# Seven block products for the up-projection of a gated conv FFN

**Profile.** One profiled execution on the slowest core, in us unless ns is written; L12 is line 12 of the kernel. 1 busy time (PEld: TensorE's weight loads), 2 busy tenths in 40 slices (PEclk: granted clock), 3 DMA queues, 4 the chain that ended last, 5 costly groups with the idle time before them and its releaser, 6 DMA issues.

```text
span 2482.0 us, 33701 instructions
## 1 busy us (share of the span) xinstructions
PE 2444.4 (98%) x12862; PEld 2096.6 (84%) x12862; DVE 1142.9 (46%) x2139; ACT 797.4 (32%) x1641; POOL 1115.2 (45%) x1469
## 2 busy tenths in 40 slices
PE   7999999999999999999999999999999999999997
PEld 6888888888888888888888888888888888888887
DVE  6623466235653367455767625676311343300235
ACT  5212443224432354335433124433233322211222
POOL 3145520464116530365424495666566344333443
PEclk9999999999999999999999999999999999999999
DMA  3132111321122211224445434244434212222512
GB/s 133 54 103 90 60 34 39 105 87 50 35 73 84 80 45 31 87 86 139 133 147 178 128 123 150 92 145 145 148 123 152 93 62 93 67 81 79 181 62 77
DMA packets 127225, 240.38 MB, mean 97 GB/s; under 512 B 10568, under 2 KB 67496, under 8 KB 127064
## 3 DMA queue, kind: packets, MB, share of 16 engines
q1 hardware_dynamic: 85112, 205.83, 24.5%
q10 hardware_dynamic: 41952, 32.40, 4.7%
HBM read 187.50 MB, written 50.60 MB: 96 GB/s over the span
## 4 chain that ended last, share of the span: by engine, by line
PE 94%; DVE 3%; ACT 1%; issue 1%; DVEq 1%; POOL 1%; DMA 0%; POOLq 0%; ACTq 0%
PE ps L2201 24%; PE ps L2203 24%; PE ps L2202 24%; PE ps L2247 3%; PE ps L2249 3%; PE ps L2248 3%; PE ps L2427 2%; PE ps L2337 2%; PE ps L2352 2%; PE ps L2447 2%; PE ps L2329 1%; PE ps L2460 1%; PE ps L2461 1%; PE ps L2319 1%; DVE small L1822 0%
## 5 line engine op out<-in xcount | busy, mean ns | idle before, releaser
L1007 POOL TENSOR_TENSOR unit_l<-unit_raw,unit_h 128x256 fp32r<-128x256 f32 x544 | 461.6, 882 | 475.2 <-ACT unit_h L1047 475.2
L2201 PE MATMUL ps<-ht_h,unit_h 128*128 128x512 f32 (+1 forms) x1408 | 508.2, 361 | 0.3 <-issue 0.3
L2203 PE MATMUL ps<-ht_h,unit_l 128*128 128x512 f32 (+1 forms) x1408 | 498.3, 354 | 0.0
L2202 PE MATMUL ps<-ht_l,unit_h 128*128 128x512 f32 (+1 forms) x1408 | 498.2, 354 | 0.0
L2201 PE MATMUL ps<-h_h,unit_h 128*128 128x512 f32 (+1 forms) x1056 | 378.0, 358 | 0.0
L2202 PE MATMUL ps<-h_l,unit_h 128*128 128x512 f32 (+1 forms) x1056 | 377.5, 357 | 0.0
L2203 PE MATMUL ps<-h_h,unit_l 128*128 128x512 f32 (+1 forms) x1056 | 377.0, 357 | 0.0
L879 POOL TENSOR_TENSOR unit_h<-unit_raw,colt 128x256 fp32r<-128x256 f32 x320 | 200.9, 658 | 345.8 <-DMA unit_raw<-w 345.4
L2203 PEld LDWEIGHTS ps<-ht_h,unit_l 128*128 128x128 f32 x1408 | 266.0, 189 | 37.2
L2201 PEld LDWEIGHTS ps<-ht_h,unit_h 128*128 128x128 f32 x1408 | 266.3, 189 | 36.3 <-issue 0.7
L2202 PEld LDWEIGHTS ps<-ht_l,unit_h 128*128 128x128 f32 x1408 | 266.3, 189 | 35.9 <-issue 0.5
(11 more groups left out here) (282 smaller groups left out, 4176.1 us busy)
## 6 DMA issues: line engine op xcount, KB each, us to landing
unit_raw<-w SPq DMA_DIRECT2D x229, 512.0 KB, 3.4
bw<-exponent_rows_scratch ACTq DMA_DIRECT2D x40, 256.0 KB, 3.7
gate_scratch<-g_st SPq DMA_DIRECT2D x28, 256.0 KB, 3.5
ym_scratch<-y_st ACTq DMA_DIRECT2D x40, 128.0 KB, 1.9
ya_scratch<-ya_st ACTq DMA_DIRECT2D x40, 128.0 KB, 2.5
zo_scratch<-o_st SPq DMA_DIRECT2D x34, 128.0 KB, 1.7
xs<-xt SPq DMA_DIRECT2D x2, 2048.0 KB, 14.9
gw<-gate_scratch SPq DMA_DIRECT2D x16, 256.0 KB, 3.1
```

The lines of the kernel that those rows point to most:

```text
L1007: last = nc.gpsimd.tensor_tensor(unit_l[:, slot, k:k + 2], unit_raw[:, slot, k:k + 2], unit_h[:, slot, k:k + 2].bitcast(F32), ALU.subtract)
L2201: mm(out_ap, wh, hi(k + k_first), start=first and k == 0, stop=False)
L2202: mm(out_ap, wh, lo(k + k_first), start=False, stop=False)
L2203: ins = mm(out_ap, wl, hi(k + k_first), start=False, stop=last and k == kts - 1)
```

**Old kernel.**

| | before |
|---|---|
| median of three runs | 2482.47 us |
| span of the profiled execution | 2482.0 us |
| TensorE busy | 2444.4 us (98%) |
| TensorE weight loads | 2096.6 us (84%) |
| VectorE / ScalarE / GpSimd busy | 1142.9 / 797.4 / 1115.2 us |
| HBM read / written | 187.50 / 50.60 MB |
| granted TensorE clock, mean | 0.998 |

**Reference program.**

```python
def mlstm_and_attention(x): ...            # unchanged: merged (T, 1024) from both branches

def encoder_layer(x, ...):
    ...
    x = x + rmsnorm(merged @ w_out, post_mix_norm)        # 1024 x 1024
    h2 = rmsnorm(x, pre_ffn_norm)
    a, gate = jnp.split(h2 @ w_ffn_up, 2, axis=-1)        # 1024 x (2 * 2816)
    a = centred_depthwise_conv(a, ffn_conv_w, ffn_conv_b) # 3 taps along the tokens
    f = jax.nn.gelu(a, approximate=True) * gate
    x = x + rmsnorm(f @ w_ffn_down, post_ffn_norm)        # 2816 x 1024
    return x

# y_prompt: 256 tokens, y_sample: 1024 tokens, the same parameters for both
```

**Modification.** The up-projection of one tile pair (128 columns of `a` and 128 of the gate) is a block product: weights A11 and A12 (first and second half of the inputs, for `a`), A21 and A22 (for the gate), activations B11, B12, B21, B22 (input half by token side). It is computed by Strassen's method in Winograd's form, with seven products of four input blocks instead of eight. S1 = A21 + A22, S2 = S1 - A11, S3 = A11 - A21 and S4 = A12 - S2 are made by VectorE for each tile pair, then split into high and low parts; the sums T1 to T4 of the activations are made once for each chunk. P1 to P7 are added in PSUM and by VectorE. The chunks are 640 and 644 tokens wide, each in two sides of 320 or 322. Five tile pairs of the first chunk are done by the ordinary product ahead of this (the second chunk isn't ready by then). Then come 22 items, 17 for both chunks and 5 for the second alone. Each f goes to DRAM and comes back for the down-projection, which now follows the whole up-projection, in three token groups of 400, 440 and 440. Four weight slots are used in place of five in this part.

```diff
@@ -37,10 +37,10 @@
 FT = FF // P
 EPS = 1e-6
 FORGET_BIAS = 3.0
-W0, W1 = 512, 770
-ROW = 800
-F0, F1 = 511, 769
+W0, W1 = 640, 644
+SIDE = (W0 // 2, W1 // 2)
 T1 = T - W1
+F0, F1 = W0 - 1, T - W0 + 1
 BIG = 1e30
...
+FRONT = 5
+ITEMS = FT
+BOTH = FT - FRONT
+RING = 4
+GROUPS_DOWN = [(0, 400), (400, 840), (840, T)]
+U_ITEM, U_DOWN = 2 * FRONT, 2 * FRONT + 2 * ITEMS
+U_END = U_DOWN + 9 * KT
+K_LAST = 16
+PRODUCTS = ["P1", "P6", "P5", "P2", "P7", "P3", "P4"]
+BLOCK_OF = {"P1": "A11", "P6": "S2", "P5": "S1", "P2": "A12", "P7": "S3", "P3": "S4", "P4": "A22"}
+SIDE_OF = {"P1": "B11", "P6": "T2", "P5": "T1", "P2": "B21", "P7": "T3", "P3": "B22", "P4": "T4"}
+BANK_OF = {"P1": 0, "P2": 0, "P6": 2, "P7": 2, "P5": 4, "P3": 4, "P4": 6}
+BLOCKS = ["A11", "S1", "S3", "A22", "S2", "A12", "S4"]
+PART = {"B11": (0, 8), "B21": (1, 3), "B22": (2, 13), "T1": (4, 9), "T2": (5, 11), "T3": (6, 12), "T4": (7, 10)}
...
-WCH = [[(0, W0)], [(0, W0), (W0, W1)]]
-LAST_CH = [(0, 256), (256, 512), (512, W1)]
+WCH = [[(0, SIDE[0]), (SIDE[0], W0)], [(0, SIDE[1]), (SIDE[1], W1)]]
+LAST_CH = [(0, 224), (224, 440)]
+F_PAIRS_TAIL = {1: (0, 1), 2: (2, 3, 4), 3: (5, 6, 7), 4: (8, 9, 10)}
+F_PAIRS = [{2: (0, 1), 3: (2, 3), 4: (4, 5), 5: (6, 7), 6: (8, 9), 7: (10,)},
+           {4: (0, 1, 2), 5: (3, 4, 5), 6: (6, 7, 8), 7: (9, 10)}]
...
+def item_tile(i):
+    return FRONT + i if i < BOTH else i - BOTH
+def item_chunks(i):
+    return (0, 1) if i < BOTH else (1,)
+def product_done(i, name, c):
+    cs = item_chunks(i)
+    return 7 * sum(len(item_chunks(n)) for n in range(i)) + PRODUCTS.index(name) * len(cs) + cs.index(c) + 1
+def item_act(i, step, c):
+    cs = item_chunks(i)
+    return 3 * sum(len(item_chunks(n)) for n in range(i)) + step * len(cs) + cs.index(c) + 1
+def item_dve(i, step, c):
+    cs = item_chunks(i)
+    return 4 * sum(len(item_chunks(n)) for n in range(i)) + step * len(cs) + cs.index(c) + 1
...
+def ffn_slot(j):
+    return (j + 3) % RING
...
+    def block_of(i, name):
+        a, g = ffn_slot(U_ITEM + 2 * i), ffn_slot(U_ITEM + 2 * i + 1)
+        if name in ("S1", "S2", "S4"):
+            n = ("S1", "S2", "S4").index(name)
+            return x_h[n][:], x_l[n][:], x_raw[n][:]
+        slot, k = {"A11": (a, 0), "A12": (a, 4), "S3": (g, 0), "A22": (g, 4)}[name]
+        return unit_h[:, slot, k:k + 4], unit_l[:, slot, k:k + 4], unit_raw[:, slot, k:k + 4]
...
+            def load_ffn(j):
+                slot = ffn_slot(j)
+                before = j - RING
+                if before < 0:
+                    sp.wait_ge(s_used, out_used(B_OUT[1] + (3, 5, 6, 7)[j]))
+                elif U_ITEM <= before < U_DOWN:
+                    i = (before - U_ITEM) // 2
+                    sp.wait_ge(g_done, product_done(i, ("P2", "P4")[before % 2], item_chunks(i)[-1]))
+                else:
+                    sp.wait_ge(s_used, ffn_used(before))
+                sp.dma_start(unit_raw[:, slot], w[ffn_dram(j):ffn_dram(j) + 1]
+                             .rearrange("o p (k c) -> (o p) k c", c=P)).then_inc(s_unit[slot], 16)
...
+            def load_f(g, q):
+                t0, t1 = (0, 8, 16, FT)[q:q + 2]
+                a, b = GROUPS_DOWN[g]
+                sp.dma_start(f_raw[g][:, t0:t1, 1], f_d[t0:t1, :, a:b].rearrange("k p t -> p k t")).then_inc(s_fl[q], 16)
...
+            for i in range(ITEMS):
+                if i:
+                    store_f(i - 1)
+                if i == BOTH:
+                    sp.wait_ge(s_f[0], stored(0, BOTH - 1))
+                    sp.wait_ge(s_f[1], stored(1, -1))
+                    for q in range(3):
+                        load_f(0, q)
+                load_ffn(U_ITEM + 2 * i + RING)
+                load_ffn(U_ITEM + 2 * i + RING + 1)
+            store_f(ITEMS - 1)
+            for d in range(RING, 9 * KT):
+                if d == 25:
+                    sp.wait_ge(s_used, ffn_used(U_DOWN + down_unit(0, 7, 0)))
+                    sp.wait_ge(s_x1, 16 * KT)
+                    load_xo(0)
+                if d == 49:
+                    sp.wait_ge(s_used, ffn_used(U_DOWN + down_unit(1, 7, 0)))
+                    load_xo(1)
+                load_ffn(U_DOWN + d)
+                if d == RING:
+                    sp.wait_ge(s_f[1], stored(1, ITEMS - 1))
+                    for q in range(3):
+                        load_f(1, q)
+                if d == 34:
+                    store_y(0)
+                    for q in range(3):
+                        load_f(2, q)
+                if d == 52:
+                    sp.wait_ge(s_used, ffn_used(U_DOWN + down_unit(1, 7, 2)))
+                    load_xo(2)
+                if d == 56:
+                    store_y(1)
...
+            def item_lo(i):
+                for n, name in enumerate(BLOCKS):
+                    if n == 0:
+                        pool.wait_ge(w_sum, 4 * i + 3)
+                    if name == "S2":
+                        pool.wait_ge(w_sum, 4 * i + 4)
+                    pool.wait_ge(w_hi, 7 * i + n + 1)
+                    hi, lo, raw = block_of(i, name)
+                    for k in range(0, 4, 2):
+                        last = nc.gpsimd.tensor_tensor(lo[:, k:k + 2], raw[:, k:k + 2], hi[:, k:k + 2].bitcast(F32),
+                                                       ALU.subtract)
+                    last.then_inc(w_lo, 1)
...
+            def block_sums(i):
+                for j in (U_ITEM + 2 * i, U_ITEM + 2 * i + 1):
+                    dve.wait_ge(s_unit[ffn_slot(j)], ffn_landed(j))
+                if i:
+                    dve.wait_ge(g_done, product_done(i - 1, "P5", item_chunks(i - 1)[-1]))
+                else:
+                    dve.wait_ge(fr_b12, 1)
+                a11, a22 = block_of(i, "A11")[2], block_of(i, "A22")[2]
+                a21 = block_of(i, "S3")[2]
+                V.tensor_tensor(x_raw[0][:], a21, a22, ALU.add).then_inc(w_sum, 1)
+                dve.drain()
+                V.tensor_tensor(x_raw[1][:], x_raw[0][:], a11, ALU.subtract).then_inc(w_sum, 1)
+                V.tensor_tensor(a21, a11, a21, ALU.subtract).then_inc(w_sum, 1)
+            def last_block_sum(i):
+                if i:
+                    dve.wait_ge(g_done, product_done(i - 1, "P3", item_chunks(i - 1)[-1]))
+                dve.drain()
+                V.tensor_tensor(x_raw[2][:], block_of(i, "A12")[2], x_raw[1][:], ALU.subtract).then_inc(w_sum, 1)
...
+            front_taps(0)
+            dve.wait_ge(n_rs, 3)
+            dve.wait_ge(s_xr, 32)
+            residual(1, 0)
+            residual(1, 1)
+            front_f(0)
+            residual(1, 2)
+            add_square(1, 1, 1)
+            residual(1, 3)
+            add_square(1, 1, 2)
+            front_taps(1)
+            residual(1, 4)
+            add_square(1, 1, 3)
+            residual(1, 5)
+            front_f(1)
+            add_square(1, 1, 4)
+            residual(1, 6)
+            add_square(1, 1, 5)
+            residual(1, 7)
+            front_taps(2)
+            add_square(1, 1, 6)
+            add_square(1, 1, 7)
+            front_f(2)
+            dve.wait_ge(n_rs, 4)
+            for k in range(4):
+                h2_value(1, k)
+            front_taps(3)
+            for k in range(4, KT):
+                h2_value(1, k)
+            front_f(3)
+            second_lo("B11", 0)
+            side_sum(1, "T1")
+            second_lo("B22", 1)
+            side_sum(1, "T3")
+            side_sum(1, "T2")
+            second_lo("B21", 2)
+            side_sum(1, "T4")
+            front_taps(4)
+            second_sums_lo("T2", 2)
+            block_sums(0)
+            last_block_sum(0)
+            second_sums_lo("T1", 0)
+            front_f(4)
...
+            for t in range(FRONT):
+                bank = 4 * ((t + 1) % 2)
+                if t == 0:
+                    pe.wait_ge(o_ev, 2 * KT - 1)
+                elif t == 1:
+                else:
+                    pe.wait_ge(c_t1, t - 1)
+                if t == 3:
+                    feature_sum(1, 1)
+                pe.wait_ge(s_split, U_B + B_UP0 + 2 * t + 1)
+                if t == 0:
+                    front_unit_by_tile(0, bank).then_inc(s_used, 1)
+                    feature_sum(1, 0)
+                    pe.wait_ge(n_rs, 2)
+                elif t < FRONT - 1:
+                    front_unit(2 * t, bank, (0, 1)).then_inc(s_used, 1)
+                    if t > 1:
+                        pe.wait_ge(c_f, t - 1)
+                    if t % 2:
+                        pe.wait_ge(n_rs, 3 + t // 2)
+                if t < FRONT - 1:
+                    pe.wait_ge(s_split, U_B + B_UP0 + 2 * t + 2)
+                    front_unit(2 * t + 1, bank + 2, (0, 1)).then_inc(s_used, 1)
+                else:
+                    front_unit(2 * t, bank, (1,))
+                    pe.wait_ge(c_f, t - 1)
+                    pe.wait_ge(s_split, U_B + B_UP0 + 2 * t + 2)
+                    front_unit(2 * t + 1, bank + 2, (1,)).then_inc(fr_b12, 1)
```

(223 more changed lines are left out.)

1127 lines of the change are left out of this document (595 added, 532 removed).

**Predicted.** The prediction took the kernel to be bound by TensorE almost everywhere. From 2482.5 us it took off 57 us of matmuls and added 30 us of waits (10, 5 and 15), giving 2455 us, range 2434 to 2472.

**Effect.** Run time went up by 0.96%.

The changed kernel takes 2506.80 us (median of four runs, 2504.78 to 2508.70), the kernel before 2482.74 us beside it. The ratio is 1.0096, with a 95% interval of 1.0081 to 1.0110. The forecast was 2455 us and faster.

A forecast was written before the change was run, and what follows sets the result against it.

The forecast's parts named there:

- the gross gain: Up-projection matmuls on TensorE fall from 618 to 559 us; the output projection gives 2 back, leaving 57 us.
- the down-projection stays as it is: The down-projection's matmul time on TensorE was taken as unchanged, so it adds nothing to the sum.
- the single-chunk items: In five second-chunk items, GpSimd's subtractions before P6 make the loop 15.0 us against 12.5, about 10 us over four items.
- the front: Beside the front tiles VectorE also carries the second chunk's norm, at nearly 0.9 us a pass; 5 us allowed.
- f coming back: Weight loads queue behind returning f loads of 4.4 to 4.8 MB; four slots do not cover it, 15 us in all.
- late in all 22 items: Strongest way to slower: VectorE and GpSimd late in every item, 3 us each, about 2506 us; slower had chance 0.04.

**Why the prediction was wrong.**

Forecast were 2455 us (2434 to 2472) and faster; measured were 2506.8 us and 1.0% slower.

**The main cause.** Seven products in place of eight save TensorE 60 us of matmuls, by the distances of their starts, and the gain was there: an eighth product put back into the 17 items that serve both chunks cost 55.6 us. But the change made TensorE wait in three places behind the merge, 69 us in all against 5 us before, and behind most of the long waits it ran at half clock, 14 us more. Three edits at once that shorten the waits in all three places, and leave TensorE as many columns to stream, brought the kernel to 2459.9 us, 46.9 us less than the changed one and 0.95% faster than the one before. Two of the three leave out work of GpSimd and VectorE, so this measures what the waits cost.

**Held: the gross gain.** The forecast put it at 57 us, from a distance of 9 ns plus 0.434 ns a column. The mean distances at 320 to 440 columns came out up to 1.5 ns shorter, and the gain was 60 us. That the down-projection stays as it is was off by 2 to 3 us.

**Held in its mechanism, too small: the single-chunk items.** For the five items of the second chunk alone the forecast had the five blocks that GpSimd splits ahead of the second product setting a loop of 15.0 us against 12.5, 10 us in all. With half of GpSimd's subtractions left out in the last four items the kernel took 2495.1 us, 11.7 less, so GpSimd it was. The waits measured 18 us. The second products of these items started 18.2 to 20.1 us apart. One subtraction took 1.00 to 1.08 us and not 0.88, each second product began at half clock, and the longest wait (6.1 us) was also for late weights: it fell to 3.8 us where only the loads of f were spread out.

```profile
L1171 POOL TENSOR_TENSOR unit_l<-unit_raw,unit_h 128x256 fp32r<-128x256 f32 x24 | 25.3, 1077 | 16.0 <-DVE unit_raw L2408 16.0
L1171 POOL TENSOR_TENSOR sum_l<-sum_raw,sum_h 128x256 fp32r<-128x256 f32 x18 | 17.7, 1004 | 0.0
```

**The step that failed most: the front.** The forecast allowed 5 us for VectorE carrying the second chunk's norm beside the front tiles (the five tile pairs done by the ordinary product); the waits there were 24 us, 16 of them on VectorE. It was an allowance and not a sum. The kernel before ran this norm beside 22 tiles of up-projection, the changed one beside five. A count of passes would have shown it: between 1502 and 1600 us VectorE made 30 passes 644 wide for the second chunk at 1.17 to 1.28 us, 36.2 us (9.7 + 9.4 + 9.4 + 7.7), beside 25.1 us of 640-wide passes for the first chunk's norm and sums (8.0 + 7.6 + 5.1 + 4.4) and the taps of the convolution. VectorE was busy for 83.8 of the 98 us. In the forecast a pass was "nearly 0.9 us" from a 512-wide row, while the trace of the kernel before has this very norm, 770 wide then, at 1.19 us:

```profile
L2001 DVE TENSOR_TENSOR acc<-acc,sq 128x770 f32<-128x770 f32 x14 | 16.6, 1185 | 9.0 <-ACT sq L1031 8.8
```

The groups of VectorE from 1502 to 1600 us in the changed kernel:

```profile
L2312 DVE TENSOR_TENSOR x<-x,xr 128x644 f32<-128x644 f32 x8 | 9.7, 1212 | 0.6
L2303 DVE TENSOR_TENSOR acc_sq<-acc_sq 128x644 f32<-128x644 f32 x8 | 9.4, 1175 | 1.8 <-ACT acc_sq L1245 1.3
L2309 DVE SCALAR_TENSOR_TENSOR x<-x,colt,rs_sq 128x644 f32<-128x644 f32 x8 | 9.4, 1171 | 0.5
...
L2303 DVE TENSOR_TENSOR acc_sq<-acc_sq,sq_b 128x644 f32<-128x644 f32 x6 | 7.7, 1280 | 0.6 <-ACT sq_b L1245 0.3
```

With a part of these passes left out the kernel took 2491.4 us, 15.5 less, and the longest wait there fell from 11.8 to 2.3 us. One wait of 7.7 us in this place, ahead of the first item, stayed at 6.4 us. By the chain that ended last it stands behind ScalarE's work on the last front tile and on the activation sums; no run has tested this.

**Held in its mechanism, too small: f coming back.** The forecast saw weight units queue behind 4.4 to 4.8 MB of f and four slots that don't cover it, 15 us in all. The waits at the group changes were 7.2 and 13.7 us, and part of a 6.1 us wait in the items. With the same loads issued one at a time between weight loads the kernel took 2487.4 us, 19.4 less. Missed was that SyncE first waits out eight stores of y ahead of the second of these loads, so that the next weight unit was issued 15 us behind the last one and not 4.4; what this alone costs no run shows. The Trainium skill (DMA: Bandwidth & Descriptors, "Queues, rings and completion order") says that each DMA engine consumes the descriptors of one ring in order; the 12.7 us landing of a 512 KB unit against a median of 3.5 agrees.

**Not in the forecast: the clock.** The forecast priced no matmul at 1.2 GHz; but 110 matmuls started at 1.4 to 2.2 times the usual distance, 103 of them while the granted clock was 0.50 behind waits, and this took 14.0 us. With spare matmuls put into eight of the waits 41 such matmuls were left, with 5.3 us, and the kernel took 2499.9 us, 6.9 us less, with more work. What did not reach the end was hidden: ahead of the first item's second product GpSimd's low part came no earlier.

**The sum again.** 60 us saved, 64 us of waits added (69 less 5), 14 us of slow clock: 18 us slower of the 24 measured. TensorE's timeline has most of the rest. The first matmul behind each long wait took about 0.3 us more than its median and is not among the 110 (2 us). The distance from the matmul ahead of a wait was longer by another 0.16 us besides the idle time, at each of 17 waits (2 us more than before). The f32 matmuls that sum the squares, 23 where there were 19 and three of them at half clock, took 1.5 us more. The forecast named "late in all 22 items" as the way to a slower kernel, at 2506 us. The time is the same by chance: the two-chunk items behind the first had no wait (100.00 us busy of each 100 from 1700 to 2000 us).

**What to carry to other kernels.**

When a change removes work from the engine that sets the pace, the same work of the other engines has less time to hide in. Count their passes over the shortened stretch, at the width and rate that a row shows, as a sum and not as an allowance; look above all at the transitions (a norm that had 22 tiles of cover now has five) and at the short variant of a loop. Issue large loads in pieces between the small ones that the busy engine needs next; keeping a store that waits for its data from standing ahead of them in an engine's program looks worth a try too, but was not tried here. To each wait of TensorE of some microseconds add 1 to 3 us of half clock, as in this kernel, if TensorE is on the path behind it.

**What the hardware showed beyond the forecast.**

VectorE and GpSimd slow each other. The same addition, 640 wide, took 0.82 us while GpSimd was idle (1518 to 1524 us), and 1.15 to 1.35 us 644 wide while it was busy (1586 to 1599 us); here are two from VectorE's timeline:

```profile
1518.58 0.82 DVE L2303 TENSOR_TENSOR acc_sq<-acc_sq 128x640 f32<-128x640 f32 x1 [0.80 <-ACT acc_sq L1245]
...
1585.91 1.35 DVE L2303 TENSOR_TENSOR acc_sq<-acc_sq,sq_b 128x644 f32<-128x644 f32 x1
```

The busy times of the stretches they come from (PE, PEld, DVE, ACT, POOL):

```profile
1518.00:1524.00 6.00, 5.81 (x40) 5.54 (x38) 4.25 (x5) 2.63 (x4) 0.00 (x0) 1.00 0.28 109
1586.00:1599.00 13.00, 1.58 (x11) 1.32 (x9) 12.42 (x10) 6.23 (x10) 13.00 (x11) 0.64 0.57 207
```

The Trainium skill (GPSIMD Engine Reference, "8. Key points") has GpSimd share its SBUF interfaces with VectorE and contend with instructions that read two SBUF inputs; the rows agree. The width is not the reason, nor is ScalarE. At 1526.61 us a 644-wide addition took 0.83 us, and at 1527.56 us, when GpSimd had begun, the next took 1.34, with ScalarE busy beside both. The other way round GpSimd's 128x256 subtraction took 0.74 us in the median of 261 with VectorE idle, and 1.32 us in the median of 107 that lay wholly beside VectorE's work.

Matmuls of 320 columns start 147 ns apart although the record of each weight load is about 190 ns long, so these loads overlap the matmuls and did not bound them. Narrower ones are another matter: at 224 and 216 columns, in the last part of the down-projection, the distance was 111 and 112 ns, where 9 ns plus 0.434 ns a column give 106 and 103. And one matmul record on its own says little: its length of 0.31 us at 320 columns is twice the engine's pace.
